# Three attention stages in a two-layer transformer step: per-engine order written out by hand, separate buffers, modulation chunks moved into the projection

**Trace summary.** The page is one execution under the profiler, slowest core; times in us unless marked ns, Lnnn a source line. Parts: engine busy times, 40 slices in busy tenths (PEclk is TensorE's granted clock), DMA queues, the critical chain, the costliest instruction groups (busy, mean ns, idle before and its releaser), DMA issues.

```text
span 2480.1 us, 26703 instructions
## 1 busy us (share of the span) xinstructions
PE 2131.3 (86%) x9538; PEld 1735.1 (70%) x9538; DVE 1693.4 (68%) x2020; ACT 1344.9 (54%) x1832; POOL 46.2 (2%) x80
## 2 busy tenths in 40 slices
PE   3944779978657799999999999999969997866997
PEld 3733658866445688888888888888848885655886
DVE  5378377753463689898989898989975545344554
ACT  2422244434331687878787878787844434343443
POOL 1010000000000000000000000000000000000000
PEclk9956789989557899999999999999979998858999
DMA  9543358734003599999999999999954553202551
GB/s 374 180 152 104 130 208 314 308 140 159 0 15 146 214 358 353 351 353 351 353 351 354 352 356 349 355 349 356 373 204 169 189 182 120 84 17 86 202 186 51
DMA packets 80598, 573.41 MB, mean 231 GB/s; under 512 B 9088, under 2 KB 9728, under 8 KB 12272
## 3 DMA queue, kind: packets, MB, share of 16 engines
q1 hardware_dynamic: 70112, 508.59, 54.4%
q0 software_dynamic: 7936, 57.05, 6.2%
q10 hardware_dynamic: 2448, 6.41, 0.7%
HBM read 570.97 MB, written 1.05 MB: 231 GB/s over the span
## 4 chain that ended last, share of the span: by engine, by line
PE 73%; issue 12%; DVE 9%; ACT 3%; DMA 2%; POOL 1%; ACTq 0%; POOLq 0%; DVEq 0%
PE ps L527 21%; PE ps L529 21%; PE ps L528 21%; PE ps L743 2%; PE ps L719 2%; PE ps L822 1%; PE ps L829 1%; DMA arena<-in_ada 1%; PE ps L797 1%; PE ps L642 1%; DVE ps L1497 1%; DVE Z L1330 1%; PE ps L731 1%; DVE xt_low L1404 1%; DVE arena L1522 1%
## 5 line engine op out<-in xcount | busy, mean ns | idle before, releaser
L1670 DVE TENSOR_TENSOR weights_low<-ring,weights_high 128x1024 fp32r<-128x1024 f32 x672 | 803.8, 1224 | 63.1 <-ACT weights_high L1153 49.1
L1153 ACT ACTIVATE weights_high<-ring 128x1024 fp32r<-128x1024 f32 x672 | 710.5, 1060 | 105.4 <-PE ps L529 92.4
L527 PE MATMUL ps<-weights_high,xt_high 128*128 128x512 f32 x1808 | 729.7, 404 | 36.6 <-DVE xt_low L1404 24.7
L529 PE MATMUL ps<-weights_high,xt_low 128*128 128x512 f32 x1808 | 712.6, 394 | 0.0
L528 PE MATMUL ps<-weights_low,xt_high 128*128 128x512 f32 x1808 | 712.4, 394 | 0.0
L1411 DVE TENSOR_TENSOR weights_low<-ring,weights_high 128x1024 fp32r<-128x1024 f32 x294 | 357.7, 1224 | 244.0 <-ACT weights_high L988 242.5
L988 ACT ACTIVATE weights_high<-ring 128x1024 fp32r<-128x1024 f32 x294 | 307.3, 1057 | 335.9 <-PE ps L529 320.7
L527 PEld LDWEIGHTS ps<-weights_high,xt_high 128*128 128x128 f32 x1808 | 345.0, 191 | 110.8 <-DVE xt_low L1404 26.9
L529 PEld LDWEIGHTS ps<-weights_high,xt_low 128*128 128x128 f32 x1808 | 344.0, 190 | 73.7
L528 PEld LDWEIGHTS ps<-weights_low,xt_high 128*128 128x128 f32 x1808 | 345.5, 191 | 68.4 <-issue 1.0
L527 PE MATMUL ps<-weights_high,hT_high 128*128 128x512 f32 x712 | 283.4, 398 | 5.5 <-DVE hT_low L1448 4.2
(11 more groups left out here) (192 smaller groups left out, 1474.1 us busy)
## 6 DMA issues: line engine op xcount, KB each, us to landing
ring<-in_stream SPq DMA_DIRECT2D x483, 1024.0 KB, 4.9
Z<-in_ada POOLq DMA_DIRECT2D x42, 1024.0 KB, 5.1
arena<-in_ada POOLq DMA_DIRECT2D x6, 1024.0 KB, 16.4
Z<-in_na POOLq DMA_DIRECT2D x1, 2048.0 KB, 7.8
Z<-in_dil POOLq DMA_DIRECT2D x1, 2048.0 KB, 12.2
band<-in_band ACTq DMA_DIRECT2D x2, 768.0 KB, 18.7
X<-in_x SPq DMA_DIRECT2D x1, 1024.0 KB, 5.4
gate_mix<-in_rows ACTq DMA_DIRECT2D x2, 512.0 KB, 9.6
```

What stands on the lines that cost most here:

```text
L527: nc.tensor.matmul(out, xh, wh, start=n, stop=False, skip_group_check=True)
L529: return nc.tensor.matmul(out, xl, wh, start=False, stop=last, skip_group_check=True)
L1153: act.activation(WH[:, slot, :], raw, ACT.Copy).then_inc(m["hi_ready"], 1)
L1670: nc.vector.tensor_tensor(WL[:, slot, :], raw, WH[:, slot, :].bitcast(F32), ALU.subtract).then_inc(m["lo_ready"], 1)
```

**Timings so far.**

- Time, median of 3 runs: 2490.25 us (2489.54 to 2490.9)
- The profiled execution's own time: 2481.82 us
- Its span: 2480.1 us
- TensorE busy in the span: 2131.3 us (86%)
- VectorE busy: 1693.4 us (68%)
- ScalarE busy: 1344.9 us (54%)
- HBM traffic over the span: 231 GB/s

**Reference program.**

```python
for l in range(DEPTH):
    mod = jax.nn.silu(c) @ ada_w[l] + ada_b[l]
    ...
    hn = adaln(x, mix_norm_g[l], sh_m, sc_m)
    (a_q, a_k, a_v, b_qd, b_kvd, b_kr, c_q, c_k, c_v,
     c_qi, c_ki, c_wi, d_q, d_k, d_v) = jnp.split(hn @ w_in[l], IN_SPLITS, axis=-1)
    o_a = diff_attention(...)            # two softmaxes, p0 - lam * p1, then a norm
    o_b = latent_attention(...)          # norms, two more projections, rope
    o_c = indexed_sparse_attention(...)  # index scores choose 64 keys of each row
    o_d = chunk_band_attention(...)
    y = jnp.concatenate([o_a, o_b, o_c, o_d], axis=-1) @ w_out[l]
    x = x + g_m[:, None, :] * y
    ...
```

**Patch.** The loop over units is replaced by one written list for each engine and stage, in which work of several groups alternates; semaphore numbers are derived from the position of a unit in these lists. The groups' transposed queries and keys, the selection's work area, the replicated index keys, the rope buffer and the softmax sums have places of their own, some in the area of the split activations, which is idle during attention. Softmax sums of part A are folded into one factor, so that four scalings go. The zeroing of the masked index keys moves from VectorE to GpSimd. Of the 18 modulation chunks 14 are added up during the first projection, one after every second piece of weights and four behind the last, and four within attention. ScalarE's list is written in the same way (not shown). The wide attention has the scores of two units ahead in place of one.

```diff
-ADA_IN_B = 5
+ADA_IN_GEMM = 14
+assert ADA_EARLY + ADA_IN_GEMM + 4 == ADA_MID
...
+FILLED = Order("A0 A1 C3 C2 B0 B1 B2 B3 B4 B5 C0 B6 B7 B8 B9 D0 D1 C1", "N00 N01 N10 N11 L00 L01 L10 L11")
+SCORED = Order("A00 A01 I00 I01 A10 A11 I10 I11 B00 B10 D00 D10 C00 C10", "N00 N10 N01 N11 L00 L10 L01 L11")
...
+TURNED = Order("A01 A11 B00 B10 D00 D10 C00 C10", "N00 N10 N01 N11 L00 L10 L01 L11")
+COMBINED = Order("A01 A11")
+INDEXED = Order("I00 I01 I10 I11")
...
-        QK = arena[:, 0:4096].rearrange("p (g n) -> p g n", g=2)
+        QK = {"A": arena[:, 0:1024], "B": arena[:, 0:2048], "latent": arena[:, 1024:1792], "C": arena[:, 2048:3584],
+              "D": xt_words[:, 2304:3328], "N0": arena[:, 0:1024], "N1": arena[:, 1024:2048], "L0": arena[:, 2048:3072],
+              "L1": arena[:, 3072:4096]}
...
+        KB = xt_words[:, 0:768].rearrange("p (b h n) -> p b h n", b=2, h=4)
+        squared = xt_words[:, 768:1024].rearrange("p (h e) -> p h e", h=4)
+        den = xt_words[:, 3328:3384].rearrange("p (n h) -> p n h", h=4)
+        KIREP = xt_words[:, 1280:1536].rearrange("p (b n) -> p b n", b=NB)
+        picks = [xt_words[:, 1536:1792].rearrange("p (i k) -> p i k", i=2),
+                 xt_words[:, 1792:2304].rearrange("p (i k) -> p i k", i=2)]
...
-            us = units_of(0)
-            for n, u in enumerate(us):
-                if n == 0:
-                    root(0, 4)
-                    for a in range(ADA_EARLY, ADA_EARLY + ADA_IN_B):
-                        load_ada(a + ADA_RING)
-                a = ADA_EARLY + ADA_IN_B + n
-                if a < ADA_MID:
-                    load_ada(a + ADA_RING)
-                if n >= 1 and us[n - 1].comb is not None:
-                    root(4, 8)
+            for a in range(ADA_EARLY, ADA_EARLY + ADA_IN_GEMM):
+                load_ada(a + ADA_RING)
+            pool.wait_ge(lam_exp_in, 1)
+            pool.memset(KI4, 0.0).then_inc(ki_cleared, 1)
+            root(0, 4)
+            for a in range(ADA_EARLY + ADA_IN_GEMM, ADA_EARLY + ADA_IN_GEMM + 2):
+                load_ada(a + ADA_RING)
+            for b in range(NB):
+                root(4, 8)
...
@@ TensorE @@
-                us = units_of(layer)
+
                 pe.wait_ge(gemm_out, 2 * sum(GEMM_GROUPS[:2 * layer + 1]))
-                fills(us[0].g, 0, us[0].g.n_fills)
-                score(us[0])
-                for n, u in enumerate(us):
-                    part = fill_part(u)
-                    if part and last_of_group(u):
-                        fills(*part)
-                    if n + 1 < len(us):
-                        score(us[n + 1])
-                    if part and not last_of_group(u):
-                        fills(*part)
-                    if u.pu is not None:
-                        values(u)
+                fill(layer, "A0")
+                fill(layer, "A1")
+                score(layer, "A00")
+                fill_index_keys(layer)
+                score(layer, "A01")
+                fill(layer, "C2")
+                fill(layer, "B0")
+                score(layer, "I00")
+                score(layer, "I01")
+                fill_latent_keys(layer)
+                turn(layer, "A01")
+                latent_queries(layer, 0)
+                score(layer, "A10")
+                latent_queries(layer, 1)
+                values(layer, "A01")
+                latent_values(layer, 0)
+                score(layer, "A11")
+                latent_values(layer, 1)
+                fill(layer, "C0")
+                score(layer, "I10")
+                fill_heads(layer, "B6")
+                fill_heads(layer, "B7")
+                score(layer, "I11")
+                fill_heads(layer, "B8")
+                turn(layer, "A11")
+                fill_heads(layer, "B9")
+                fill(layer, "D0")
+                score(layer, "B00")
+                score(layer, "B10")
+                fill(layer, "D1")
+                values(layer, "A11")
+                score(layer, "D00")
+                turn(layer, "B00")
+                score(layer, "D10")
+                values(layer, "B00")
+                turn(layer, "B10")
+                fill(layer, "C1")
+                values(layer, "B10")
+                turn(layer, "D00")
+                score(layer, "C00")
+                turn(layer, "D10")
+                values(layer, "D00")
+                score(layer, "C10")
+                values(layer, "D10")
+                turn(layer, "C00")
+                values(layer, "C00")
+                turn(layer, "C10")
+                values(layer, "C10")
+
+            def wide_attention():
+
+                names = SCORED.names(LAYERS)
+                pe.wait_ge(gemm_out, 2 * sum(GEMM_GROUPS[:2 * LAYERS + 1]))
+                for name in FILLED.names(LAYERS)[0:2]:
+                    fill(LAYERS, name)
+                score(LAYERS, names[0])
+                for name in FILLED.names(LAYERS)[2:4]:
+                    fill(LAYERS, name)
+                score(LAYERS, names[1])
+                for n, name in enumerate(names):
+                    turn(LAYERS, name)
+                    if n + 2 < len(names):
+                        score(LAYERS, names[n + 2])
+                    if n + 4 < len(names):
+                        fill(LAYERS, FILLED.names(LAYERS)[n + 4])
+                    values(LAYERS, name)
...
@@ VectorE @@
+                    if g == 0 and p % 2 == 1:
+                        ada_step(ADA_EARLY + (p - SPLITS) // 2)
+                if g == 0:
+                    lambda_sums()
+                    for a in range(2 * GEMM_GROUPS[g] - SPLITS // 2, ADA_IN_GEMM):
+                        ada_step(ADA_EARLY + a)
...
+            def combine(layer, b):
+
+                n0, n1 = (place(layer, f"A{b}{part}") for part in range(2))
+                nk = P * (b + 1)
+                dve.wait_ge(probs, WEIGHED(layer, f"A{b}1"))
+                link(nc.vector.reciprocal(rden[:, 0, :], den[:, n1, :]))
+                link(nc.vector.scalar_tensor_tensor(rden[:, 0, :], rden[:, 0, :], lamc[:, 4 + layer:5 + layer], den[:, n0, :],
+                                                    ALU.mult, ALU.mult))
                 for h in range(4):
                     s = head_slot(h)
-                    p0 = PR[:, 1 - par, s, 0:u.nk]
-                    ins = nc.vector.tensor_scalar(p0, p0, rden[:, 1 - par, h:h + 1], None, ALU.mult)
-                link(ins)
-                for h in range(4):
-                    s = head_slot(h)
-                    p0, p1 = PR[:, 1 - par, s, 0:u.nk], PR[:, par, s, 0:u.nk]
-                    ins = nc.vector.scalar_tensor_tensor(p0, p1, rden[:, par, h:h + 1], p0, ALU.mult, ALU.add)
+                    p0, p1 = PR[:, n0 % 2, s, 0:nk], PR[:, n1 % 2, s, 0:nk]
+                    ins = nc.vector.scalar_tensor_tensor(p0, p1, rden[:, 0, h:h + 1], p0, ALU.mult, ALU.add)
                 ins.then_inc(combined, 1)
...
+                def more_ada(n):
+                    if layer == 0:
+                        ada_step(ADA_EARLY + ADA_IN_GEMM + n)
+
                 dve.wait_ge(gemm_out, 2 * sum(GEMM_GROUPS[:2 * layer + 1]))
-                bias(us[0])
-                for n, u in enumerate(us):
-                    if u.first_of_group and u.g.gi + 1 < len(GROUPS) and GROUPS[u.g.gi + 1].layer == layer:
-                        prepare(GROUPS[u.g.gi + 1])
-                    if fill_part(u) and fill_part(u)[0].kind == "B" and fill_part(u)[1] == 6:
-                        prepare_rope(GROUPS[u.g.gi + 1])
-                    if n + 1 < len(us) and us[n + 1].kind != "I":
-                        bias(us[n + 1])
-                    finish(u)
-                    if layer == 0 and ADA_EARLY + ADA_IN_B + n < ADA_MID:
-                        ada_step(ADA_EARLY + ADA_IN_B + n)
-                    if n >= 1 and us[n - 1].pu is not None:
-                        store(us[n - 1])
-                store(us[-1])
+                prepare_index(layer)
+                more_ada(0)
+                bias(layer, "A00")
+                bias(layer, "A01")
+                norm_latent(layer)
+                more_ada(1)
+                if layer == 0:
+                    lambdas()
+                combine(layer, 0)
+                index_add(layer, "I00")
+                index_add(layer, "I01")
+                bias(layer, "A10")
+                store_squares(layer, "A01")
+                bias(layer, "A11")
+                rope_latent(layer)
+                combine(layer, 1)
+                select_keys(layer, 0)
+                index_add(layer, "I10")
+                store_normed(layer, "A01")
+                index_add(layer, "I11")
+                bias(layer, "B00")
+                bias(layer, "B10")
+                store_squares(layer, "A11")
+                bias(layer, "D00")
+                store_normed(layer, "A11")
+                bias(layer, "D10")
+                store(layer, "B00")
+                select_keys(layer, 1)
```

(183 more changed lines are left out.)

281 lines of the change are left out of this document (126 added, 155 removed).

**Predicted.** The prediction took TensorE's busy time at the low clock, plus ends and gaps, to bound the attentions. From 2490 us, -43 (attention 0), +6 (projection), -33 (attention 1) and -12 (wide) gave 2408 us, range 2380 to 2446.

**Outcome.** Run time went down by 5.6%.

The changed kernel takes 2348.4 us (median of four runs, 2347.5 to 2353.9) against 2489.9 us: a ratio of 0.944, interval 0.942 to 0.946, or 141 us less. The profiled span falls from 2480.1 to 2345.5 us.

The account below looks back on a forecast made before the run.

Parts of the forecast that it names:

- TensorE's busy time as a floor: In the three attentions: TensorE's old busy time stays and becomes the limit, giving stages of 104, 105 and 70 us.
- The busy term: TensorE's busy time kept from the old order: 73 us in attention 0, 82 in the second, 59 in the wide one.
- a projection that was to grow by 6: First projection: VectorE at 69 of 78 us and 14 MB more loads were to add 6 us.
- the sum: All stage terms together: -43 + 6 - 33 - 12 = -82 us, from 2490 to 2408 us.
- The gaps: In the three attentions: pipeline fill, ends and gaps added to TensorE's busy time, 31, 23 and 11 us.
- this term: Attention 0: moving 14 chunks cuts VectorE's need from 104 to about 70 us, TensorE's 73 becomes the limit; 43 us less.
- The feared side: First projection: late modulation loads stall VectorE and TensorE, costing 66 us, total 2513 us; chance of slower 0.04.

**Why the prediction had the direction right and the size wrong.**

**Main cause of the outcome.** The written order lets TensorE, VectorE and ScalarE work at the same time in the attentions, where each had waited for the other two: in attention 1 TensorE's waits ahead of the transposes of probabilities fell from 25 us to 1. The three attentions went from 150, 128 and 78 us to 91, 80 and 51, together 134 of the 135 us by which the profiled span fell (141 us between the medians). With only the wide attention put back to scores one unit ahead, the changed kernel took 2370.7 us in place of 2348.4; with only the modulation chunks put back into attention 0 it took 2379.1, so the rest of the change is worth 106 of the 2485.4 us of the kernel before. For the two four-group attentions the cause is read from traces: no run parts the order there from the separate buffers that it needs, from the four scalings saved and from the zeroing moved to GpSimd (VectorE's busy time in attention 1 fell by 4 us, from 61 to 57). In attention 1 the chain that ends last holds as much of VectorE as before (39 us, 37 before), but 24 us of TensorE in place of 58 and 12 of ScalarE in place of 24.

**The step that failed: TensorE's busy time as a floor.** The prediction took the busy time that TensorE showed in the old order (73 us in attention 0, 82 in a stretch of 138 that holds attention 1 and the end of its projection, 59 in the wide one) as work that stays, called TensorE at the low clock the new limit, and added gaps. The busy term was mis-sized: 73 became 61, 73 (attention 1 alone) became 60, and 59 became 42, with the same number of matmuls. These 42 us, with 7 for a projection that was to grow by 6 and grew by nothing, are nearly all of the 53 by which the sum (82 us less) missed the 135 of the spans. The gaps came out about right: 31, 23 and 11 us were allowed, and 30, 20 and 10 are measured. That is luck in part, since the chain that ends the four-group attentions goes through VectorE now more than through TensorE (39 and 24 us in attention 1).

The granted clock rose from 0.56, 0.59 and 0.63 to 0.72, 0.76 and 0.86. The Trainium skill says, in "TensorE: Matmul & The Clock Gate", Part 1, that the throttled state is the default and that activity releases it. The traces agree: the granted clock is 1.00 (2.4 GHz) in the wide attention after, from 2048 to 2078 us, where TensorE is busy 26 of 30 us, and 0.50 (1.2 GHz) in the old attention 1 from 696 to 720 us, where it is busy 7 of 24. The busy share alone does not tell the level, though: from 615 to 629 us in attention 1 after, the clock is 0.50 with TensorE busy 12 of 14 us. The Trainium skill also says, in "Perfetto Trace Analysis", section Identifying the Most-Contended Engine, that the busy share of matmuls is not a good measure of how close TensorE is to roofline, because pipelined instructions look smaller in the trace. Here 75% busy in attention 1 (60 of 80 us) did not say how much more would fit, and the reason was the clock: 156 extra transposes, about half as many matmuls again, raised it from 0.76 to 0.96, and the stage was no longer (79.9 and 80.1 us). What pipelining has to do with it no run here shows.

**Was it the clock, or the order?** The clock followed the order more than it made the gain. With extra transposes that nothing reads ahead of TensorE's waits (156 in each four-group attention, 112 in the wide one), the old order ran at 0.73, 0.79 and 0.90, and the kernel took 2471.5 us, 14 less than before; attention 0 was no shorter (151 us), attention 1 and the wide one 6 and 7 us. The extra transposes hold some 22 us of the chains that end the three stages last, so the clock by itself is worth between 14 and some 37 of the 141 us (an estimate from these two numbers). In attention 1 TensorE's other matmuls took about 53 us there in place of 73, less than the 60 of the changed kernel, and yet the stage took 122 us against its 80. In the wide attention, where the clock may be worth 7 to 18 of the 27 us, its share stays open.

**What holds the four-group attentions now.** More VectorE than TensorE, which the prediction had as the limit. Taking 9 us of key selection from VectorE in each made them 7.3 and 7.5 us shorter. As many extra transposes as above, added to the new order, made TensorE busy 8 and 5 us longer and neither of the two stages longer (4 us in the whole kernel). But with them the chain that ends attention 1 last goes through TensorE for 46 us in place of 24, so little more may fit; no run goes further. Without them VectorE's chain of small dependent steps is the largest part (39 of 80 us), with 3 us at the start of attention 1 until the first scores are there and 9 us of waits for values near its end. In the wide attention TensorE still holds 30 of 51 us of that chain and ScalarE 18, and there the extra transposes cost 3.5 us.

**The modulation chunks.** The prediction counted 34 us of VectorE out of attention 0 and 6 us as the price in the projection. There was no price in the projection: it ended at 119.0 us (119.9 before), with VectorE busy 62 of 77 us and 369 GB/s on the queues. Two of the 14 chunks ran behind its end, in attention 0, so the move took about 28 us of VectorE out of that stage. In the old order the move alone gave 10 us, in the new one 31. Part of the difference is an 11 us wait in the old order's run: ScalarE needed sums that stood behind the late chunks in VectorE's order. A second comparison has no such wait: attention 0 and 1 do the same work but for the chunks and a few small steps, and all 18 of them (44 us of VectorE) make attention 0 22 us longer than attention 1 in the old order (150 and 128 us) and 40 us longer in the new order with the chunks put back (120 and 80). So in the old order half of the chunks' time fell into waits that VectorE had anyway, and in the new one nearly all of it counts. The two parts of the change are worth more together than apart, and the prediction, by which TensorE becomes the limit of attention 0 only once VectorE's need falls, had the reason of this term right only for the new order.

**The feared side.** A projection starved by the modulation loads (66 us by the prediction's estimate) didn't happen. The trace after shows what is left of that risk: three of the four chunks behind the last weights were waited for (two are shown), and the first bias of attention 0 came at 133.2 us, 14 us after the projection's end, while in attention 1 it came 4 us after. Of the 14 us, 6 are waits for loads and 7 the adding up of three chunks.

```profile
120.87 0.75 DVE L1395 TENSOR_SCALAR Z<-Z,csilu 128x1024 f32<-128x1024 f32 x1 [1.08 <-DMA Z<-in_ada]
...
127.73 1.28 DVE L1398 SCALAR_TENSOR_TENSOR Z<-Z,csilu 128x1024 f32<-128x1024 f32 x1 [4.79 <-DMA Z<-in_ada]
...
133.18 0.69 DVE L1580 SCALAR_TENSOR_TENSOR ps<-ps,alibi 128x512 f32<-128x512 f32 x1
```

The 10 us by which this bias came later than that of attention 1 are nearly all of what attention 0 (90.7 us) is longer than attention 1 (79.9 us).

**What to carry to other kernels.**

In a stage where no engine is full, add up the chain that ends last by engine, and ask which of its pieces the new order can put beside each other; the busy time of TensorE at a low clock is not a floor under the result, as here a denser order shortened it from 73 to 60 us in attention 1. The value of taking work off an engine depends on whether that engine still waits elsewhere: 44 us of VectorE's work made the stage 22 us longer where it did and 40 where it hardly did. A stage in which one engine has half its time free, as VectorE in this projection, can take foreign work at no cost to itself; look then at what reaches into the next stage, here 10 us at the start of attention 0.

**What the hardware showed that was not expected.**

TensorE at the low clock takes extra work nearly for nothing when the work itself raises the clock: half as many matmuls again in attention 1 raised the granted clock from 0.76 to 0.96 and the busy time by 5 us only. And the projection held its length with the DMA engines busy 0.94 of the time at 369 GB/s, with the weights on one queue and the modulation chunks on another, where before they were busy 0.60 of it at 226 GB/s.
